# FFN of all columns: nine of twelve scalings of the mixed operands on ScalarE, roundings of a tile's g behind the bank seeds of the next tile

## The edit

For k = 1, 2, 3 the three scalings of each mixed operand go from GpSimd to ScalarE: those of k = 1 between the squares, those of k = 2 and 3 between the first roundings of weights. GpSimd keeps the additions and all of k = 0. In a mixed tile the rounding of the g of the tile before goes from behind seed b to behind seed c. The rounding of the last plain tile's g, and its rest on VectorE, go into the first mixed tile, the rounding behind its seed b.

```
@@ mix_pool
-                g1, g2 = gains[:, 0, k:k + 1], gains[:, 0, k + KH:k + KH + 1]
-                x11, x12, x22 = xT[:, k, 0:HALF], xT[:, k, HALF:T], xT[:, k + KH, HALF:T]
-                nc.gpsimd.tensor_scalar(b[:, 0, :], x11, g1, None, ALU.mult)
-                nc.gpsimd.tensor_scalar(b[:, 2, :], x12, g1, None, ALU.mult)
-                link(nc.gpsimd.tensor_scalar(b[:, 1, :], x22, g2, None, ALU.mult))
+                if k == 0:
+                    nc.gpsimd.tensor_scalar(b[:, 0, :], xT[:, k, 0:HALF], gains[:, 0, k:k + 1], None, ALU.mult)
+                    nc.gpsimd.tensor_scalar(b[:, 2, :], xT[:, k, HALF:T], gains[:, 0, k:k + 1], None, ALU.mult)
+                    link(nc.gpsimd.tensor_scalar(b[:, 1, :], xT[:, k + KH, HALF:T], gains[:, 0, k + KH:k + KH + 1], None, ALU.mult))
+                else:
+                    pool.wait_ge(scaled_made, k)
@@ new
+        def mix_scale(act, k):
+            b = mix_buffer(k)
+            nc.scalar.activation(b[:, 0, :], xT[:, k, 0:HALF], ACT.Copy, scale=gains[:, 0, k:k + 1])
+            nc.scalar.activation(b[:, 2, :], xT[:, k, HALF:T], ACT.Copy, scale=gains[:, 0, k:k + 1])
+            nc.scalar.activation(b[:, 1, :], xT[:, k + KH, HALF:T], ACT.Copy, scale=gains[:, 0, k + KH:k + KH + 1]
+                                 ).then_inc(scaled_made, 1)
@@ stage_A_act
             for k in range(KD):
                 square(act, 0, k)
+                if k == 4:
+                    mix_scale(act, 1)
             for q in range(2, A_LEAD + 1):
                 split_hi(act, q)
+                if q < KH:
+                    mix_scale(act, q)
@@ stage_A_act, a mixed tile
                     seed(up, gate).then_inc(seeded_b, 1)
                     split_hi(act, p + A_LEAD + 1)
-                    if late:
-                        round_hidden(late[0] + 1, *late[1:])
+                    if held:
+                        round_hidden(*held)
+                        held = None
@@
                     seed(gate + 1, up).then_inc(seeded_c, 1)
+                    if late:
+                        round_hidden(late[0] + 1, *late[1:])
                     split_hi(act, p + A_LEAD + 2)
@@ stage_A_act, a plain tile
+                elif kind == "u" and t == PLAIN - 1:
+                    held = (q, t, c)
                 elif kind == "u":
                     round_hidden(q, t, c)
@@ stage_A_dve
                     if late:
                         rest_hidden(*late[1:3])
+                    elif t == PLAIN:
+                        rest_hidden(t - 1, c)
@@
-                    rest_hidden(t, c)
+                    if t < PLAIN - 1:
+                        rest_hidden(t, c)
```

More of the change, by code:

```diff
@@ L343, in build @@
         tables_in, page_in = sem("tables_in"), sem("page_in")
-        ones_made, own_zeroed = sem("ones_made"), sem("own_zeroed")
+        ones_made, scaled_made = sem("ones_made"), sem("scaled_made")
         h_hi_made, h_made, sq_made, acc_made = sem("h_hi_made"), sem("h_made"), sem("sq_made"), sem("acc_made")
@@ L722, in seed @@
                 return nc.scalar.mul(ps[:, to, 0:HALF], ps[:, of, 0:HALF], -1.0)
-            late = None
+            late = held = None
             for q, (kind, t, c, p, mixed) in enumerate(A_JOBS):
```

## The computation

```
def rmsnorm(x, g):
    inv = rsqrt(mean(x*x, -1) + EPS)
    return x * inv * g
def swiglu(h, wg, wu, wd):
    return (silu(h @ wg) * (h @ wu)) @ wd
x = x + 0.5 * swiglu(rmsnorm(x, norm_ffn1[0]), w_gate, w_up, w_down)   # D 1024, FF 2816
# then the attention mixer, FFN2, and layer 1 (FFN1, short conv, FFN2)
```

## The kernel as it stood

| what | value |
|---|---|
| median of 3 runs | 894.33 us |
| the profiled execution | 895.12 us |
| its span on the slowest core (core 1) | 893.5 us |
| spans of the 8 cores | 886.1 to 893.5 us |
| TensorE busy | 857.6 us (96%) |
| VectorE busy | 702.0 us (79%) |
| ScalarE busy | 523.2 us (59%) |
| GpSimd busy | 198.8 us (22%) |
| chain that ended last, by engine | PE 72%, DMA 8%, DVE 7%, issue 6%, ACT 5% |

### Its profile

The page is one execution under the profiler, slowest core; times in us unless marked ns, Lnnn a source line. Parts: engine busy times, 40 slices in busy tenths (PEclk is TensorE's granted clock), DMA queues, the critical chain, the costliest instruction groups (busy, mean ns, idle before and its releaser), DMA issues.

```text
span 893.5 us, 16687 instructions; the slowest of 8 cores (886.1 to 893.5 us)
## 1 busy us (share of the span) xinstructions
PE 857.6 (96%) x5450; PEld 698.6 (78%) x5450; DVE 702.0 (79%) x816; ACT 523.2 (59%) x743; POOL 198.8 (22%) x192
## 2 busy tenths in 40 slices
PE   4989999999999999999999989999999999999996
PEld 4989899999999999996888866556755575556664
DVE  4878968969976775978465835998899998989884
ACT  5643453453553364566543515978797778788763
POOL 5853614605622450763000000000000000000000
PEclk9999999999999999999999998999999999999998
DMA  8414223232324224359112068999999999999992
GB/s 244 124 52 138 72 87 127 78 112 96 125 74 133 92 88 136 124 186 314 48 48 95 1 209 282 297 345 344 344 323 345 344 344 322 345 345 340 330 342 86
DMA packets 27887, 176.07 MB, mean 197 GB/s; under 512 B 4080, under 2 KB 4746, under 8 KB 8732
## 3 DMA queue, kind: packets, MB, share of 16 engines
q1 hardware_dynamic: 27084, 170.18, 56.9%
q0 software_dynamic: 720, 4.82, 1.7%
HBM read 174.63 MB, written 0.37 MB: 196 GB/s over the span
## 4 chain that ended last, share of the span: by engine, by line
PE 72%; DMA 8%; DVE 7%; issue 6%; ACT 5%; SPq 0%; ACTq 0%; DVEq 0%
PE ps L494 13%; PE ps L1727 9%; PE ps L1315 8%; DMA raw_c<-in_stream 7%; PE ps L503 6%; PE ps L504 6%; PE ps L505 6%; PE ps L1033 5%; PE ps L1731 5%; ACT w_hi L452 3%; PE ps L1329 3%; DVE w_lo L459 2%; DMA raw<-in_stream 1%; PE ps L969 1%; PE ps L971 1%
## 5 line engine op out<-in xcount | busy, mean ns | idle before, releaser
L459 DVE TENSOR_TENSOR w_lo<-raw,w_hi 128x1024 fp32r<-128x1024 f32 (+2 forms) x220 | 263.6, 1215 | 67.1 <-ACT w_hi L452 65.1
L452 ACT CAST w_hi<-raw 128x1024 fp32r<-128x1024 f32 (+2 forms) x220 | 203.0, 934 | 117.6 <-PE ps L494 41.9
L459 DVE TENSOR_TENSOR w_lo<-raw_c,w_hi 128x1024 fp32r<-128x1024 f32 x114 | 133.8, 1218 | 10.6 <-ACT w_hi L452 10.0
L452 ACT CAST w_hi<-raw_c 128x1024 fp32r<-128x1024 f32 x114 | 116.5, 1049 | 27.4 <-DMA raw_c<-in_stream 9.8
L1727 PE MATMUL ps<-w_hi,hc_hi 128*67 128x512 f32 (+1 forms) x336 | 125.8, 379 | 1.2 <-DVE w_lo L459 1.1
L1727 PE MATMUL ps<-w_lo,hc_hi 128*67 128x512 f32 (+1 forms) x336 | 125.1, 377 | 0.0
L1731 PE MATMUL ps<-w_hi,hc_lo 128*67 128x512 f32 (+1 forms) x336 | 97.0, 378 | 0.0
L505 PE MATMUL ps<-h_hi,w_lo 128*128 128x258 f32 x304 | 86.5, 285 | 0.0
L504 PE MATMUL ps<-h_lo,w_hi 128*128 128x258 f32 x304 | 86.5, 284 | 0.0
L503 PE MATMUL ps<-h_hi,w_hi 128*128 128x258 f32 x304 | 86.4, 284 | 0.0
L503 PE MATMUL ps<-mix_hi,w_hi 128*128 128x258 f32 x228 | 65.4, 287 | 7.7 <-ACT ps L722 7.7
(11 more groups left out here) (372 smaller groups left out, 1836.0 us busy)
## 6 DMA issues: line engine op xcount, KB each, us to landing
raw<-in_stream SPq DMA_DIRECT2D x69, 1024.0 KB, 14.8
raw_c<-in_stream SPq DMA_DIRECT2D x57, 1024.0 KB, 21.3
raw_k<-in_stream SPq DMA_DIRECT2D x10, 1024.0 KB, 19.7
raw_s<-in_stream SPq DMA_DIRECT2D x10, 1024.0 KB, 20.7
raw<-in_stream SPq DMA_DIRECT2D x14, 512.0 KB, 4.5
raw<-in_stream SPq DMA_DIRECT2D x10, 640.0 KB, 3.9
xT<-in_xT SPq DMA_DIRECT2D x4, 516.0 KB, 8.1
wukT<-in_w_ukT POOLq DMA_DIRECT2D x1, 1024.0 KB, 10.2
```

The source lines that it names most:

```text
L452: nc.scalar.copy(kept(q)[0], raw_piece(q)).then_inc(hi_made, 1)
L459: nc.vector.tensor_tensor(lo, raw_piece(q), hi, ALU.subtract).then_inc(lo_made, 1)
```

## On the chip

Faster: a run takes 0.85% less time than it did.

The changed kernel took 887.21 us (median; the kernel before 894.33 us in the same comparison). The ratio is 0.9915 with a 95% interval of 0.9898 to 0.9931, which is 6.2 to 9.1 us less, 7.6 us in the middle.

What follows compares the result with a forecast made beforehand. TensorE was taken as the bound, busy 343.9 of 350 us between 80 and 430 us. Terms 3.8 + 1.7 + 1.5 - 0.3 gave 6.7 us in the first FFN, counted as 6 us at the end: 888.3 us, range 885.5 to 892.5.

Steps and rivals of the forecast that it cites:

- The sum for the first FFN: First FFN: 3.8 + 1.7 + 1.5 - 0.3 = 6.7 us gained.
- the first wait: TensorE's wait for ScalarE's bank seed before the first mixed tile: seed some 3 us sooner, rounding 1.0 us, 3.8 us gone.
- the clock: TensorE's granted clock over the 34 us around the long seed wait: back from 0.95 to 1.00, worth 1.7 us.
- the later waits: TensorE's seed waits after the long one, 3.9 us: 1.5 us falls, the rest waits for VectorE's running sum.
- the cost of 0.3 us: Scalings between ScalarE's squares delay the sum of squares, for which TensorE already waits 0.7 us: 0.3 us lost.
- ScalarE's wait for GpSimd: ScalarE stands 2.29 us before rounding the last mixed operand at 41.04 us; nine scalings off GpSimd make that operand early.
- the 4 us of waits in front of the weights that were feared: ScalarE's 3.9 us fall before weight roundings and squares, TensorE waits about 4 us, ending near 896 us; slower: chance 0.04.
- The last step: End of the kernel: later loads move with the first FFN, but streamed stages may keep some; 6 us counted.

## Review

### Why the prediction was right

The main cause of the gain: TensorE no longer waits for the first mixed tile's bank seed. That wait was 3.8 us on six of the eight cores and 2.9 us on two, and around it TensorE ran part of the time at half clock (granted 0.95 over 46 to 82 us on six cores and 0.91 on two, which costs 1.8 and 3.2 us; now 1.00). With the change in full but the seed held back by copies, a wait of 3.6 us and a clock of 0.91 to 0.95 came back, and the first FFN ended 5.2 of its 7.3 us later again.

- The size. 888.3 us was forecast and 887.21 measured. The sum for the first FFN was 6.7 us; its end came 7.3 us sooner (373.3 against 380.6 us, mean of eight cores). The sum came this near in part by luck. As means of eight cores the first wait gave 3.4 us in place of 3.8, the clock 2.2 in place of 1.7 and the later waits 1.8 in place of 1.5, and the cost of 0.3 us doesn't show.
- The first seed, 3.8 us. The claim was that the scalings bring it some 3 us forward, and the rounding behind it 1.0 us. With the scalings alone the wait fell to 1.0 to 1.2 us; with the roundings alone it was 2.8 to 3.3 us. On one core (core 1), seen before and after, the last plain gate was scaled on VectorE at 54.12 and then 51.30 us, and the seed came at 56.95 and then 53.13 us. So the scalings gave 2.8 us and the order 1.0 us (this core's first matmul began at 10.46 and then 10.90 us, so counted from it the scalings gave 3.3 us): both steps held, and neither part alone removes the wait. The lines before, VectorE's three and the seed:

```profile
28.72 0.68 DVE L801 TENSOR_SCALAR hid_t<-ps 128x516 f32<-128x516 f32 x1
...
42.93 2.30 DVE L459 TENSOR_TENSOR w_lo<-raw,w_hi 128x1024 fp32r<-128x1024 f32 x1 [2.66 <-ACT w_hi L452]
...
54.12 0.68 DVE L812 TENSOR_TENSOR gate_t<-ps,inv 128x516 f32<-128x516 f32 x1
...
56.95 0.37 ACT L722 ACTIVATE ps<-ps 128x258 f32<-128x258 f32 x1
```

and after:

```profile
29.47 0.68 DVE L818 TENSOR_SCALAR hid_t<-ps 128x516 f32<-128x516 f32 x1
...
51.30 0.68 DVE L829 TENSOR_TENSOR gate_t<-ps,inv 128x516 f32<-128x516 f32 x1
...
53.13 0.37 ACT L734 ACTIVATE ps<-ps 128x258 f32<-128x258 f32 x1
```

- How the scalings do it was only half seen. The forecast spoke of ScalarE's wait for GpSimd. That wait went, but the nine scalings on ScalarE also delay roundings of weights, so VectorE starts this stretch later: on that core its scaling of the sum of squares came at 29.47 in place of 28.72 us, 0.3 us later when counted from the first matmul. And GpSimd, early now, runs the sums of weights sooner, at 36.59 in place of 41.60 us on that core: a subtraction of 128x1024 beside them took 2.00 us, and 1.16 us with GpSimd idle. This is not a new cost but an earlier one, as beside the sums before the change such a subtraction took 2.30 us. VectorE won by losing its gap of 2.66 us. The Trainium skill, "GPSIMD Engine Reference", section "1. Specifications", says that GpSimd's interfaces to SBUF are shared with VectorE and contended by VectorE instructions with two SBUF inputs; the trace agrees, 2.00 against 1.16 us.
- The clock, 1.7 us forecast: 0.95 to 1.00 over 36 us is 1.8 us, and 3.2 us on the two cores that stood at 0.91. First-seed waits of 2.8 us and more went with a clock of 0.91 to 0.95 over 46 to 82 us on every core that had one; those of 1.0 to 1.2 us left it at 1.00. So whichever part of the change makes the wait that short brings the clock back as well. The Trainium skill, "TensorE: Matmul & The Clock Gate", section "What's actually happening", states two levels, 1.2 and 2.4 GHz, the lower one after idle time; the matmuls 0.21 to 0.22 us apart behind the late seed and 0.12 us apart without it agree.
- The later waits, 1.5 us forecast. Here a term was missing. The seed waits behind the first one fell by 2.6 us (from 3.9 to 1.3 us, mean of eight cores), but three waits for `w_lo`, the rest of the weights, 0.8 us together, came in. They stand in every kernel here that rounds a mixed tile's g behind seed c and in none that doesn't. With that move alone put back, the first FFN ended 1.8 us later, so the net was 1.8 us.
- The cost, 0.3 us, is a step that failed: the scalings between the squares were to delay the sum of squares. TensorE's wait for that sum did rise, from 0.65 to 0.9 us in the mean of eight cores. But it was 0.9 us with the roundings alone, where no scaling stands between the squares, and 0.65 us with the scalings alone (six cores), so the rise isn't theirs. From TensorE's first product to its first mixed one it took 41.7 us before and 41.5 us after (mean of eight cores): no cost shows, and the 4 us of waits in front of the weights that were feared didn't come either. ScalarE's 3.6 us of new work lay in its idle time.
- The last step failed too, that the streamed stages may keep some of it, 6.7 us cut to 6. They kept nothing that these runs show: 7.3 us at the end of the first FFN, and 7.6 us (6.2 to 9.1) at the end of the kernel.

The parts add up: 4.7 us for the scalings alone and 2.7 us for the roundings alone at the end of the first FFN, against 7.3 us for both.

### What to carry to other kernels

Where TensorE waits once for some microseconds, read the granted clock of the stretch around that wait and add what it costs to the price of the wait. Follow a late release back through every engine's queue: the seed was ScalarE's, the delay began on GpSimd, and VectorE carried it. On an engine that works in order, put what another engine waits for ahead of what only has to be done by the end of the tile, and then look for the next wait, which here was for the rest of the weights.

### What the runs showed of the hardware that was not expected

Shorter waits than expected brought TensorE to half clock. Waits for the first seed of 2.8 us, after tens of microseconds of dense work, did so on every core that had one. So did waits of 2.0 to 2.3 us for weights at about 21 us, as on one core (core 4) of the kernel before:

```profile
20.98 0.48 PE L494 MATMUL ps<-h_hi,w_hi 128*128 128x258 f32 x2 [2.06 <-DVE w_lo L459]
...
20.00:30.00 10.00, 9.02 (x59) 8.93 (x60) 9.38 (x11) 7.97 (x13) 9.41 (x9) 0.83 0.85 250
```

Over the first FFN of all six profiled kernels, from 14 us on, every wait of 2.0 us and more was followed or accompanied by such a stretch; of sixteen waits of 1.47 to 1.74 us three were, and of the shorter ones none.

GpSimd took 0.93 to 2.47 us for a scaling of 258 columns by a column of gains in the kernel before, and ScalarE 0.50 us for the same, 0.41 us from start to start.
